# A decoder block on eight cores: VectorE adds the causal mask while it copies a map's scores, in a new order of all steps

## The chip, the cores and the metric

The kernel runs as one program on the 8 cores of one Trainium2 chip. Each core owns 64 of the 512 tokens as queries, and all of them compute keys and values of the whole sequence for themselves, so that nothing is exchanged. The metric is the device time in microseconds (us) of the slowest core.

## The reference

```python
h = rms_norm(x, norm_g[l]); z = h @ w_in[l]            # x: (1, 512, 1024)
# A: 4 heads, two softmax maps each, 64 wide
sc = einsum('bhmqd,bhmkd->bhmqk', qb, k) * scale
p = softmax(where(key_pos <= qpos, sc, -1e30)); w = p[:, :, 0] - lam * p[:, :, 1]
# B: compressed / selected / sliding-window attention with the same queries, gated; with 8 blocks and
#    top-16 every block is selected, so selected (S) and window (W) are causal maps over all keys
# C: trailing means over 2/4/8/16 positions, a small matmul per group
g = sigmoid(mg); merged = g[0] * ya + g[1] * yb + g[2] * yc
x = x + merged @ w_out[l]
```

## The kernel before

**Tiles.** Scores are computed for 12 "maps" of 128 rows (two half-maps or two groups of 64 queries) by 512 keys: four of branch A (`sc 0` to `sc 3`), four selected (`sc 4` to `sc 7`) and four window maps (`sc 8` to `sc 11`). A map of A has a PSUM bank of its own; the eight maps of B share one bank (`B_SC`), one after the other. Keys and queries are kept in two parts (hi and lo), and a product takes three matmuls (`three`, lines 1095 to 1097).

**A map's steps.** `sc` is the product on PE and, before the change, a fourth matmul that adds the mask (line 1210). `mx` is the row maximum on DVE (line 911) and the exponential on ACT (line 690), which writes one of two buffers of `Pr`. `ps` scales the row (lines 920, 921), `pt` transposes or folds it on PE, `ptd` copies that out. Map n uses `Pr[n % 2]`, so it needs `pt` of map n-2 done. In the order of time the B maps come first, so map number 0 of `pt_jobs` is `sc 4`. Before that, buffer 0 holds `diag`, which `rrow` reads.

**Work around the maps.** `kv sw k`, `kv ak k` and `cmp k` are key/value products over one eighth (`sw`, `ak`) or one quarter (`cmp`) of the model width, 12 matmuls of 512 columns each, in banks 0 to 3. `split c k` makes hi (ACT) and lo (DVE, `lo_done`) of a weight block. `own NAME` multiplies one 1 MB item of weights with the core's own tokens. `ownh` and `osum` are the norm of the own tokens (squares on ACT, sums on GpSimd, a small matmul on PE), `kd`, `ks`, `kn`, `ktr`, `ktd` copy, square, normalise and transpose a tile of keys, `qs`, `qn`, `qtr`, `qtd` do so for queries.

**Weights.** `STREAM` lists the items in the order in which SP loads them, into 7 ring slots and 2 more. SP is one queue in order: item n waits until item n-7 is used (n-9 late in the stream). For an item of `cmp` or `ak`, "used" means that DVE has split its last block (line 470).

```python
469                if c in KV:
470                        sp.wait_ge(lo_done, unit(c, 4 * int(was.split(".")[1]) + 3) + 1)
```

**Order.** `SCHEDULE` is one written list of steps. Every engine goes through it and does its own part of each step, in that order, and waits for semaphores only. A step that is late on one engine holds all that stands behind it on that engine.

**The pool stretch.** `drain cu` (ACT, line 680) copies U out of PSUM, `pool` (line 1263) needs it. `cpt` on ACT (line 708) writes `PTc`, which `pv 2` (line 1243) reads, and `ktd ak 3` (line 642) makes the hi part of A's last key tile.

**The tail.** `wx` (64 matmuls), `av`, then `oas`, `oan` (a chain ACT, DVE, GpSimd, DVE), `otr` (transpose on PE), `otd` (ACT copies it into `oA`, line 722), `wb0` reads `oA`, `wb1` and `wb2` do not. Then merges, `mtr`, `wo`, `final`.

Of the kernel before, what the change touches and what calls it, by code (L numbers as in the profile page):

```python
# [23 lines left out]
SCHEDULE = """
    x 0, split sw 0, x 1, split sw 1, x 2, split sw 2, kv sw 0, split sw 3, x 3, x 4, kv sw 1, split sw 4, split sw 5, x 5, x 6, kv sw 2,
    split sw 6, x 7, ssq 0, kv sw 3, split sw 7, kv sw 4, ssum 0, kv sw 5, ownh, own bq.0, own bq.1, ssum 1, ssq 1, osum, bbg, consts, sums,
    kv sw 6, qs bq, drain bbg, kv sw 7, kd sw 0, ks sw 0, own ag.0, qn bq, kd sw 1, ks sw 1, kn sw 0, kd sw 2, kd sw 3, qtr bq, ks sw 2,
    qtd bq, own ag.1, split cmp 0, own aq.0, kn sw 1, ks sw 3, ktr sw 0, kn sw 2, own aq.1, own bg.0, kn sw 3, drain ag, ktd sw 0, ktr sw 1,  # L30
    rdiag, split cmp 1, cmp 0, split cmp 2, split cmp 3, ktd sw 1, qs aq, sc 4, rrow, qn aq, gates, mx 4, split ak 0, own bg.1, qtr aq, ps 4,
    cmp 1, cmp 2, split ak 1, cmp 3, sc 5, own cg.0, pt 4, gate ag, drain bg, kv ak 0, split ak 2, sc 6, qtd aq, cmpd 0, cmpd 1, gate bg,
    own cg.1, own mg0.0, mx 5, ps 5, pt 5, split ak 3, kv ak 1, ptd 4, mx 6, split ak 4, sc 7, ptd 5, ps 6, xb 0, pt 6, drain cg, own mg0.1,
    ptd 6, gtr bg, mx 7, split ak 5, gate cg, kv ak 2, xb 1, sc 8, kv ak 3, own mg0.2, ps 7, mx 8, split ak 6, own ph.0, pt 7, own mg0.3,
    sc 9, kv ak 4, sc 10, split ak 7, ps 8, mx 9, drain mg0, ptd 7, ps 9, pt 8, mx 10, pv 0, own ph.1, sc 11, ps 10, kv ak 5, pt 9, own ph.2,
    ptd 8, mx 11, pt 10, ptd 9, own ph.3, ps 11, pt 11, ptd 10, drain ph, kv ak 6, ptd 11, kv ak 7, kd ak 0, ks ak 0, kd ak 1, own mg1.0,
    kd ak 2, htr, drain pv0, own mg1.1, ks ak 1, late, phi2, kd ak 3, pv 1, own mg1.2, kn ak 0, kctr, own mg1.3, ktr ak 0, kn ak 1, drain mg1,
    ks ak 2, ktr ak 1, ktd ak 0, xn, csc, kn ak 2, ktd ak 1, own cu.0, ktr ak 2, ks ak 3, cps, own cu.1, kn ak 3, drain pv1, ktd ak 2,
    ktr ak 3, drain cu, cpt, ktd ak 3, pool, drain pool, pv 2, gtr cg, drain pv2, cw, sc 0, mx 0, sc 1, mx 1, drain cw, sc 2, own mg2.0, ps 0,
    own mg2.1, pt 0, mx 2, ps 1, ptd 0, sc 3, pt 1, ps 2, mx 3, pt 2, own mg2.2, ps 3, ptd 1, pt 3, ptd 2, own mg2.3, ptd 3, wx 0, wxd 0,  # L40
    wx 1, wxd 1, wx 2, wxd 2, wx 3, drain mg2, wx 4, wx 5, wxd 3, wx 6, wxd 4, wx 7, wxd 5, wxd 6, wxd 7, own av.0, own av.1, oas, oan,
    own wb2.0, own wb2.1, otr, otd, merge 2, own wb1.0, own wb0.0, merge1 0, merge0 0, own wb1.1, mtr 0, merge1 1, own wb0.1, merge0 1,
    own wo.0, mtr 1, own wo.1, own wo.2, final 0, own wo.3, final 1
"""


# [3 lines left out]
def hybrid_trunk(nc, xh, swh, xs_a, xs_b, wst, misc_in, late_in, xr_in, xn_in, out):  # L50
# [78 lines left out]
    with ctx:  # L129
        def sem(name):  # L130
            return ctx.enter_context(nc.semaphore(name))
# [430 lines left out]
        def _(act):  # L562
# [4 lines left out]
            for step in steps:  # L567
                kind, a = step[0], step[1]
# [115 lines left out]
                elif kind == "mx":  # L684
                    job = ("sc", a)
                    act.wait_ge(maxed, sc_jobs.index(job) + 1)
                    n = pt_jobs.index(("pt", a))
                    if n >= 2:
                        wait_pt_made(act, pt_jobs[n - 2])
                    act.activation(Pr[:, n % 2, :], map_bank(a), ACT.Exp, bias=negmax[:, n % 2:n % 2 + 1],  # L690
                                   accum_out=rowsum[:, n % 2:n % 2 + 1]).then_inc(exped, 1)
# [673 lines left out]
```

## Time and profile before

| | before |
|---|---|
| time, median of 3 runs | 202.55 us (202.19 to 203.41) |
| time of the profiled execution | 202.77 us |
| its span, slowest core (6) | 201.2 us |
| spans of the 8 cores | 199.7 to 201.2 us |
| mean granted TensorE clock | 1.000 on four cores, 0.989 to 0.991 on four |

The page counts, for each engine, the time in which an instruction of it runs; the chain of waits goes back from the last instruction through whatever released each one. An instruction's start minus the one before is its pitch, which for pipelined matmuls is shorter than its duration.

### The profile page before, as it was taken

What the parts mean: (1) busy time and instruction counts of PE and PEld (TensorE: products, weight loads), DVE (VectorE), ACT (ScalarE), POOL (GpSimd) and SP (SyncE); (2) the same over time, 40 slices, a digit from 0 to 9 for tenths busy, and PEclk for the clock granted to TensorE, in tenths of its full rate; (3) what the DMA queues carried; (4) which work ended last, traced back from release to release, by engine and by line L of the source; (5) the groups of instructions that cost most, each with busy time, mean ns of one, the idle gap of its engine ahead of it and who ended that gap; (6) DMA issues with size and microseconds to landing.
All of it is one profiled execution on the core that took longest, in us unless ns stands there. A gap on an engine that the chain in (4) does not pass through costs nothing.

```text
span 201.2 us, 3595 instructions; the slowest of 8 cores (199.7 to 201.2 us)
## 1 busy us (share of the span) xinstructions
PE 192.4 (96%) x1154; PEld 129.5 (64%) x1154; DVE 81.3 (40%) x169; ACT 68.7 (34%) x145; POOL 32.5 (16%) x53
## 2 busy tenths in 40 slices
PE   7999879999999999999999999999999999998993
PEld 7778658666768666574667674464647488865661
DVE  0376785257655766143131202266364300004401
ACT  4347900485135344331230435431632013200000
POOL 6100562472200050000000007143000000010000
PEclk9999998899999999999999999999999999999999
DMA  6999999999999907921999998999999999119802
GB/s 146 243 307 314 348 322 334 334 321 348 331 324 329 344 36 223 288 117 29 296 278 348 331 335 301 290 295 319 331 317 359 324 345 371 73 21 308 300 3 52
DMA packets 8258, 53.51 MB, mean 266 GB/s; under 512 B 944, under 2 KB 1200, under 8 KB 2224
## 3 DMA queue, kind: packets, MB, share of 16 engines
q1 hardware_dynamic: 7504, 50.39, 77.1%
q10 hardware_dynamic: 736, 2.88, 4.5%
q8 instruction: 10, 0.16, 0.3%
q14 instruction: 8, 0.07, 0.1%
HBM read 53.01 MB, written 0.26 MB: 265 GB/s over the span
## 4 chain that ended last, share of the span: by engine, by line
PE 80%; DMA 11%; SPq 2%; issue 2%; ACT 1%; DVE 1%; POOL 0%; DVEq 0%; ACTq 0%; POOLq 0%
PE PS L1087 11%; DMA ring<-wst 11%; PE PS L1031 8%; PE PS L1095 8%; PE PS L1097 8%; PE PS L1096 8%; PE PS L1255 7%; PE PS L1103 4%; PE PS L1063 4%; PE PS L1036 4%; PE PS L1040 3%; PE PS L1225 2%; PE PS L1238 2%; PE PS L1050 2%; PE PS L1070 2%; PE PS L1081 2%
## 5 line engine op out<-in xcount | busy, mean ns | idle before, releaser
L1031 PE MATMUL PS<-ring,ho 128*64 128x256 f32 x160 | 19.0, 384 | 2.3 <-DMA ring<-wst 1.8
L1087 PE MATMUL PS<-ring,ho 128*64 128x512 f32 x88 | 21.0, 601 | 0.0
L1095 PE MATMUL PS<-kv_hi,hT_hi 128*128 128x512 f32 x48 | 20.5, 426 | 0.0
L502 POOL TENSOR_SCALAR st<-st 128x4 f32<-128x4 f32 (+3 forms) x12 | 3.2, 267 | 105.9 <-DVE st L827 63.1
L1096 PE MATMUL PS<-kv_lo,hT_hi 128*128 128x512 f32 x48 | 19.6, 409 | 0.0
L1097 PE MATMUL PS<-kv_hi,hT_lo 128*128 128x512 f32 x48 | 19.6, 409 | 0.0
L690 ACT ACTIVATE Pr<-PS,st 128x512 f32<-128x512 f32 x12 | 8.2, 688 | 29.3 <-DVE st L911 19.9
L1031 PEld LDWEIGHTS PS<-ring,ho 128*64 128x64 f32 x160 | 11.4, 136 | 9.2 <-issue 5.1
L503 POOL TENSOR_TENSOR st<-st,half_pow 128x4 f32<-128x4 f32 (+3 forms) x12 | 14.0, 1168 | 1.8
L1255 PE MATMUL PS<-WT,xn_sb 128*128 128x256 f32 x64 | 14.1, 381 | 0.0
L1255 PEld LDWEIGHTS PS<-WT,xn_sb 128*128 128x128 f32 x64 | 12.1, 190 | 2.4 <-issue 0.8
L911 DVE TENSOR_REDUCE st<-PS 128x1 f32<-128x512 f32 x12 | 8.3, 689 | 12.7 <-PE PS L1210 12.3
L759 DVE TENSOR_TENSOR kv_lo<-ring,kv_hi 128x512 fp32r<-128x512 f32 x12 | 8.1, 690 | 11.2 <-ACT kv_hi L583 11.1
L1087 PEld LDWEIGHTS PS<-ring,ho 128*64 128x64 f32 x88 | 5.6, 136 | 8.7 <-issue 8.3
L1097 PEld LDWEIGHTS PS<-kv_hi,hT_lo 128*128 128x128 f32 x48 | 9.4, 196 | 2.3
L1095 PEld LDWEIGHTS PS<-kv_hi,hT_hi 128*128 128x128 f32 x48 | 9.5, 198 | 2.0
L1096 PEld LDWEIGHTS PS<-kv_lo,hT_hi 128*128 128x128 f32 x48 | 9.3, 194 | 2.1
L765 DVE SCALAR_TENSOR_TENSOR hT_lo<-head,hT_hi 128x512 fp32r<-128x512 f32 x8 | 6.0, 750 | 10.8 <-ACT hT_hi L573 10.8
L624 ACT ACTIVATE PHT<-PS,head 128x256 f32<-128x256 f32 x8 | 3.8, 474 | 14.7 <-PE PS L1255 14.7
L827 DVE TENSOR_REDUCE st<-sqk 128x4 f32<-128x256 f32 (+1 forms) x10 | 5.2, 523 | 8.8 <-ACT sqk L616 8.7
L573 ACT ACTIVATE hT_hi<-head 128x512 fp32r<-128x512 f32 x8 | 5.8, 719 | 7.7 <-DMA head<-xs_a 3.6
L926 DVE TENSOR_REDUCE st<-sqk 128x2 f32<-128x256 f32 x1 | 0.4, 420 | 19.7 <-ACT sqk L636 19.7
(234 smaller groups left out, 336.0 us busy)
## 6 DMA issues: line engine op xcount, KB each, us to landing
ring<-wst SPq DMA_DIRECT2D x39, 1024.0 KB, 13.9
more<-wst SPq DMA_DIRECT2D x4, 1024.0 KB, 13.4
head<-xs_b SPq DMA_DIRECT2D x2, 1024.0 KB, 13.3
xn_sb<-xn ACTq DMA_DIRECT2D x2, 1024.0 KB, 15.2
head<-xs_a SPq DMA_DIRECT2D x3, 512.0 KB, 8.6
misc_sb<-misc SPq DMA_DIRECT2D x1, 928.0 KB, 17.3
late_sb<-late ACTq DMA_DIRECT2D x1, 384.0 KB, 9.9
head<-xh SPq DMA_DIRECT2D x1, 280.0 KB, 2.9
```

The costliest lines, as they stand in the source:

```text
L503: return pool.tensor_tensor(dst, dst, half_pow[0:dst.shape[0], :].broadcast_to(list(dst.shape)), ALU.pow)
L690: act.activation(Pr[:, n % 2, :], map_bank(a), ACT.Exp, bias=negmax[:, n % 2:n % 2 + 1], accum_out=rowsum[:, n % 2:n % 2 + 1]).then_inc(ex ...
L759: return dve.tensor_tensor(dst, src, hi.bitcast(F32), ALU.subtract)
L911: dve.tensor_reduce(negmax[:, n % 2:n % 2 + 1], map_bank(a), AX.X, ALU.max, negate=True).then_inc(maxed, 1)
L1031: ins = pe.matmul(bank[rows_(m), 0:HB], ho[:, k, HALO:QH], w[:, o:o + HB], start=k == 0, stop=k == NK - 1)
L1036: ins = pe.matmul(bank[rows_(m), 0:HID], X[:, l, m, :], w[:, o:o + HID], start=l == 0, stop=l == LP - 1)
L1063: ins = pe.matmul(half_bank(c, i)[rows_(n), :], oT[int(c[2])][:, k, :], wk[:, o:o + HB], start=k == 0, stop=k == 3)
L1087: ins = pe.matmul(bank[rows_(n), :], ho[:, k, HALO:QH], w[:, o:o + BW], start=k == 0, stop=k == NK - 1)
L1095: pe.matmul(o, s[0], m[0], start=start, stop=False)
L1096: pe.matmul(o, s[0], m[1], start=False, stop=False)
L1097: return pe.matmul(o, s[1], m[0], start=False, stop=stop)
L1255: ins = pe.matmul(wx_bank(a), xn[:, t, a * P:(a + 1) * P], WT[:, t, :, :].rearrange("p h q -> p (h q)"), start=t == 0, stop=t == NT - 1)
```

## The change

The mask matmul goes. In `mx` DVE now adds the mask to the scores while it copies them from PSUM into `Pr` (semaphore `masked`), then takes the row maximum from `Pr`; ACT's exponential reads and writes `Pr`. The next map's product on PE waits for `masked`, not for the exponential. The wait for `Pr` to be free moves from ACT to DVE. `csc` keeps its own mask matmul.

```diff
 # PE, sc
-                            pe.wait_ge(exped, shared[-1] + 1)
+                            if sc_jobs[shared[-1]][0] == "csc": ...
+                            else: pe.wait_ge(masked, ...)
-                    three(map_bank(a), (Q_hi[:, uq, :], Q_lo[:, uq, :]), k, True, False)
-                    pe.matmul(map_bank(a), identb[:, :], mask[:, :], start=False, stop=True).then_inc(scores, 1)
+                    three(map_bank(a), (Q_hi[:, uq, :], Q_lo[:, uq, :]), k, True, True).then_inc(scores, 1)
 # DVE, mx
-                    dve.tensor_reduce(negmax[:, n % 2:n % 2 + 1], map_bank(a), AX.X, ALU.max, negate=True).then_inc(maxed, 1)
+                    if n >= 2:
+                        wait_pt_made(dve, pt_jobs[n - 2])
+                    elif n == 0:
+                        wait_tr_made(dve, ("rrow", 0))
+                    dve.tensor_tensor(Pr[:, n % 2, :], map_bank(a), mask[:, :], ALU.add).then_inc(masked, 1)
+                    dve.wait_ge(masked, n + 1)
+                    dve.tensor_reduce(negmax[:, n % 2:n % 2 + 1], Pr[:, n % 2, :], AX.X, ALU.max, negate=True).then_inc(maxed, 1)
 # ACT, mx
-                    if n >= 2:
-                        wait_pt_made(act, pt_jobs[n - 2])
-                    act.activation(Pr[:, n % 2, :], map_bank(a), ACT.Exp, ...
+                    act.activation(Pr[:, n % 2, :], Pr[:, n % 2, :], ACT.Exp, ...
```

`STREAM` and `SCHEDULE` are written anew. Their parts that matter here:

```diff
 STREAM
-sw.0 sw.1 bq.0 bq.1 ag.0 ag.1 aq.0 cmp.0 aq.1 bg.0 bg.1 ak.0 cg.0 cg.1 ak.1 mg0.0 mg0.1 mg0.2 ph.0 mg0.3
+sw.0 sw.1 bq.0 bq.1 ag.0 cmp.0 ag.1 aq.0 bg.0 aq.1 bg.1 ak.0 cg.0 cg.1 mg0.0 mg0.1 mg0.2 mg0.3 ak.1 ph.0
 ...
-mg2.3 av.0 av.1 wb2.0 wb2.1
+mg2.3 wb2.0 av.0 av.1 wb2.1
 SCHEDULE, head
-split sw 2, kv sw 0, split sw 3, x 3, x 4, kv sw 1, split sw 4, split sw 5, x 5, ...
+split sw 2, split sw 3, split sw 4, kv sw 0, x 3, split sw 5, x 4, kv sw 1, x 5, ...
-kv sw 5, ownh, own bq.0, own bq.1, ssum 1, ssq 1, osum, bbg, consts, sums, kv sw 6, qs bq, drain bbg,
-kv sw 7, kd sw 0, ks sw 0, own ag.0, qn bq, ...
+own bq.0, ssum 0, ssq 0, ownh, ssum 1, osum, own bq.1, ssq 1, consts, sums, qs bq, bbg, kv sw 6, qn bq,
+kv sw 7, kd sw 0, ks sw 0, ... own ag.0, own ag.1, qtr bq, own aq.0, cmp 0, own bg.0, ktr sw 0, own aq.1,
 SCHEDULE, around cmp
-ktd sw 0, ktr sw 1, rdiag, split cmp 1, cmp 0, split cmp 2, split cmp 3, ktd sw 1, qs aq, sc 4, ...
+own bg.1, ktr sw 1, cmp 1, ktd sw 1, sc 4, gates, split cmp 3, rrow, cmp 2, mx 4, sc 5, drain bg, qn aq,
+split ak 0, split ak 1, qtr aq, ps 4, qtd aq, cmp 3, own cg.0, mx 5, pt 4, split ak 2, ps 5, sc 6, own cg.1,
+own mg0.0, mx 6, kv ak 0, ptd 4, cmpd 0, cmpd 1, split ak 3, ...
 SCHEDULE, pool stretch and A's maps
-drain cu, cpt, ktd ak 3, pool, drain pool, pv 2, gtr cg, drain pv2, cw, sc 0, mx 0, sc 1, mx 1, ...
+drain cu, ktd ak 3, cpt, pool, drain pool, pv 2, gtr cg, drain pv2, sc 0, mx 0, sc 1, sc 2, mx 1, ps 0,
+sc 3, cw, own mg2.0, pt 0, drain cw, ptd 0, ps 1, mx 2, mx 3, own mg2.1, pt 1, own mg2.2, ps 2, ps 3,
+ptd 1, own mg2.3, pt 2, pt 3, drain mg2, ptd 2, ptd 3, own wb2.0, wx 0, ...
 SCHEDULE, tail
-own av.1, oas, oan, own wb2.0, own wb2.1, otr, otd, merge 2, own wb1.0, own wb0.0, merge1 0, ...
+own av.1, own wb2.1, own wb1.0, oas, oan, merge 2, otr, merge1 0, otd, own wb0.0, merge0 0, ...
```

## Rows read from the trace of the kernel before

**Rows 1.** The page: busy share of PE, granted clock in 40 slices, bytes moved.
```profile
PE 192.4 (96%) x1154; PEld 129.5 (64%) x1154; DVE 81.3 (40%) x169; ACT 68.7 (34%) x145; POOL 32.5 (16%) x53
...
PEclk9999998899999999999999999999999999999999
...
GB/s 146 243 307 314 348 322 334 334 321 348 331 324 329 344 36 223 288 117 29 296 278 348 331 335 301 290 295 319 331 317 359 324 345 371 73 21 308 300 3 52
```

**Rows 2.** Waits of PE over the whole span: total us, times, longest.
```profile
PE PS L1031 <- DMA ring<-wst: 1.8, 2, 1.4
...
PE PS L1031 <- DVEq L846: 0.5, 1, 0.5
...
PE PS L1263 <- ACT U L680: 0.5, 1, 0.5
```

**Rows 3.** Chain that ended last, in order of time: start us, us, what.
```profile
34.34 0.43 PE PS L1097
...
67.17 0.23 PE PS L1210
67.40 1.88 PE PS L1031 x16
69.28 0.59 PE PS L1103 x4
69.87 0.23 PE PS L1095
```

**Rows 4.** Instruction groups by form: busy us, mean ns | idle before, releasers.
```profile
L911 DVE TENSOR_REDUCE st<-PS 128x1 f32<-128x512 f32 x12 | 8.3, 689 | 12.7 <-PE PS L1210 12.3 <-DVE zbg L882 0.3 <-DVE G L878 0.2
...
L759 DVE TENSOR_TENSOR KA_lo<-PS,KA_hi 128x512 fp32r<-128x512 f32 x4 | 2.8, 692 | 3.7 <-ACT KA_hi L642 3.3 <-DVE oB L899 0.3
...
L827 DVE TENSOR_REDUCE st<-sqk 128x8 f32<-128x512 f32 x4 | 2.7, 682 | 5.1 <-ACT sqk L616 5.1
```

**Rows 5.** Timeline of PE, 25 to 33 us: own bq.0, own bq.1, kv sw 6.
```profile
25.89 1.95 PE L1031 MATMUL PS<-ring,ho 128*64 128x256 f32 x16 [1.38 <-DMA ring<-wst]
28.26 1.95 PE L1031 MATMUL PS<-ring,ho 128*64 128x256 f32 x16 [0.43 <-DMA ring<-wst]
...
32.70 0.48 PE L1095 MATMUL PS<-kv_hi,hT_hi 128*128 128x512 f32 x1
```

**Rows 6.** Timeline of GpSimd: the last sum before osum.
```profile
27.33 1.30 POOL L516 TENSOR_TENSOR sso<-sqo 128x64 f32<-128x64 f32 x1
```

**Rows 7.** Timeline of DVE and its wait at the gates, 56 to 58 us.
```profile
56.59 0.17 DVE L877 TENSOR_SCALAR G<-G 128x12 f32<-128x12 f32 x1 [0.27 <-DVE zqa L848]
...
57.21 0.69 DVE L911 TENSOR_REDUCE st<-PS 128x1 f32<-128x512 f32 x1 [0.18 <-DVE G L878]
```

**Rows 8.** Core 6, three weight loads issued from 74.6 us: issue to landing.
```profile
DMA to landing us min/median/max: 7.4/10.3/12.0
```

**Rows 9.** Core 6, first three loads issued from 92.6 us: issue to landing.
```profile
DMA to landing us min/median/max: 6.7/10.3/15.2
```

**Rows 10.** Core 0, first three loads issued from 91.7 us: issue to landing.
```profile
DMA to landing us min/median/max: 4.8/7.9/11.1
```

**Rows 11.** Timeline of ACT, pool stretch: PTc copies, hi of A's last key tile.
```profile
142.31 1.11 ACT L708 ACTIVATE T<-PS 32x128 f32<-32x128 f32 x4
143.44 0.60 ACT L642 ACTIVATE KA_hi<-PS 128x512 fp32r<-128x512 f32 x1
```

**Rows 12.** Timeline of all engines, pool stretch: PE's pool and pv 2.
```profile
142.64 1.08 PE L1263 MATMUL PS<-late_sb,U 80*128 80x64 f32 x8 [0.48 <-ACT U L680]
...
143.65 0.65 PE L1243 MATMUL PS<-T 128*64 128x256 f32 x4
```

**Rows 13.** Timeline of PE, tail: otr, then wb1.0.
```profile
182.48 0.41 PE L1103 MATMUL PS<-ident,zag 128*128 128x128 f32 x2 [0.49 <-DVEq L936]
182.93 1.95 PE L1063 MATMUL PS<-ring,oBg 128*64 128x256 f32 x16
```

**Rows 14.** Timeline of ACT, tail: otd.
```profile
183.04 0.38 ACT L722 ACTIVATE oA<-PS 128x256 f32<-128x256 f32 x1 [3.94 <-PE PS L1103]
```

More of the change, by code:

```diff
@@ L16 @@
 WINDOWS = (2, 4, 8, 16)
-STREAM = """sw.0 sw.1 bq.0 bq.1 ag.0 ag.1 aq.0 cmp.0 aq.1 bg.0 bg.1 ak.0 cg.0 cg.1 ak.1 mg0.0 mg0.1 mg0.2 ph.0 mg0.3 ph.1 ph.2 ph.3 mg1.0
-    mg1.1 mg1.2 mg1.3 cu.0 cu.1 mg2.0 mg2.1 mg2.2 mg2.3 av.0 av.1 wb2.0 wb2.1 wb1.0 wb0.0 wb1.1 wb0.1 wo.0 wo.1 wo.2 wo.3""".split()
+STREAM = """sw.0 sw.1 bq.0 bq.1 ag.0 cmp.0 ag.1 aq.0 bg.0 aq.1 bg.1 ak.0 cg.0 cg.1 mg0.0 mg0.1 mg0.2 mg0.3 ak.1 ph.0 ph.1 ph.2 ph.3 mg1.0
+    mg1.1 mg1.2 mg1.3 cu.0 cu.1 mg2.0 mg2.1 mg2.2 mg2.3 wb2.0 av.0 av.1 wb2.1 wb1.0 wb0.0 wb1.1 wb0.1 wo.0 wo.1 wo.2 wo.3""".split()
 ITEM = 2048
@@ L26 @@
 SCHEDULE = """
[L27 to L42, printed above, removed]
@@ L43 @@
-    own wo.0, mtr 1, own wo.1, own wo.2, final 0, own wo.3, final 1
+    x 0, split sw 0, x 1, split sw 1, x 2, split sw 2, split sw 3, split sw 4, kv sw 0, x 3, split sw 5, x 4, kv sw 1, x 5, kv sw 2, x 6,
+    kv sw 3, split sw 6, kv sw 4, kv sw 5, x 7, split sw 7, own bq.0, ssum 0, ssq 0, ownh, ssum 1, osum, own bq.1, ssq 1, consts, sums, qs bq,
+    bbg, kv sw 6, qn bq, kv sw 7, kd sw 0, ks sw 0, split cmp 0, kd sw 1, kd sw 2, ks sw 1, split cmp 1, rdiag, drain bbg, kn sw 0, own ag.0,
+    own ag.1, ks sw 2, qtr bq, own aq.0, cmp 0, drain ag, own bg.0, qtd bq, kn sw 1, ktr sw 0, gate ag, kd sw 3, kn sw 2, ks sw 3, kn sw 3,
@@ new lines @@
+    ktd sw 0, split cmp 2, own aq.1, qs aq, own bg.1, ktr sw 1, cmp 1, ktd sw 1, sc 4, gates, split cmp 3, rrow, cmp 2, mx 4, sc 5, drain bg,
+    qn aq, split ak 0, split ak 1, qtr aq, ps 4, qtd aq, cmp 3, own cg.0, mx 5, pt 4, split ak 2, ps 5, sc 6, own cg.1, own mg0.0, mx 6,
+    kv ak 0, ptd 4, cmpd 0, cmpd 1, split ak 3, sc 7, kv ak 1, kv ak 2, gate bg, ps 6, gtr bg, own mg0.1, pt 5, ptd 5, own mg0.2, xb 0, xb 1,
+    sc 8, pt 6, mx 7, split ak 4, mx 8, drain cg, own mg0.3, kv ak 3, ptd 6, ps 7, sc 9, pt 7, ptd 7, mx 9, ps 8, kv ak 4, sc 10, own ph.0,
@@ new lines @@
+    split ak 5, pt 8, drain mg0, pv 0, sc 11, split ak 6, split ak 7, mx 10, ptd 8, kv ak 5, ps 9, pt 9, mx 11, ps 10, gate cg, ptd 9,
+    own ph.1, own ph.2, pt 10, own ph.3, ps 11, ptd 10, kv ak 6, drain ph, pt 11, ptd 11, kv ak 7, drain pv0, kd ak 0, own mg1.0, late,
+    kd ak 1, ks ak 0, htr, ks ak 1, own mg1.1, kn ak 0, phi2, kn ak 1, kd ak 2, kd ak 3, pv 1, ks ak 2, xn, own mg1.2, kctr, ks ak 3,
+    own mg1.3, drain mg1, ktr ak 0, kn ak 2, ktr ak 1, csc, ktr ak 2, ktd ak 0, own cu.0, kn ak 3, drain pv1, ktd ak 1, own cu.1, cps,
@@ new lines @@
+    ktd ak 2, ktr ak 3, drain cu, ktd ak 3, cpt, pool, drain pool, pv 2, gtr cg, drain pv2, sc 0, mx 0, sc 1, sc 2, mx 1, ps 0, sc 3, cw,
+    own mg2.0, pt 0, drain cw, ptd 0, ps 1, mx 2, mx 3, own mg2.1, pt 1, own mg2.2, ps 2, ps 3, ptd 1, own mg2.3, pt 2, pt 3, drain mg2,
+    ptd 2, ptd 3, own wb2.0, wx 0, wx 1, wx 2, wxd 0, wx 3, wx 4, wxd 1, wx 5, wxd 2, wx 6, wxd 3, wx 7, wxd 4, wxd 5, wxd 6, wxd 7, own av.0,
+    own av.1, own wb2.1, own wb1.0, oas, oan, merge 2, otr, merge1 0, otd, own wb0.0, merge0 0, own wb1.1, mtr 0, own wb0.1, merge1 1,
@@ L44 @@
+    own wo.0, merge0 1, mtr 1, own wo.1, own wo.2, own wo.3, final 0, final 1
 """
@@ L265, in hybrid_trunk @@
         q_normed, lam_s, lam_e, fac_done = sem("q_normed"), sem("lam_s"), sem("lam_e"), sem("fac_done")
-        ak_tr, ak_hi, ak_free, fold_made, fold_done = (sem(n) for n in ("ak_tr", "ak_hi", "ak_free", "fold_made", "fold_done"))
+        ak_tr, ak_hi, ak_free, fold_made, fold_done, masked = (sem(n) for n in ("ak_tr", "ak_hi", "ak_free", "fold_made", "fold_done", "masked"))
         scores, maxed, exped, scaled = sem("scores"), sem("maxed"), sem("exped"), sem("scaled")
@@ L687, in _ @@
                     n = pt_jobs.index(("pt", a))
[L688 to L690 removed]
+                    act.activation(Pr[:, n % 2, :], Pr[:, n % 2, :], ACT.Exp, bias=negmax[:, n % 2:n % 2 + 1],
                                    accum_out=rowsum[:, n % 2:n % 2 + 1]).then_inc(exped, 1)
@@ L1203, in _ @@
                         if shared:
-                            pe.wait_ge(exped, shared[-1] + 1)
+                            if sc_jobs[shared[-1]][0] == "csc":
+                                pe.wait_ge(maxed, shared[-1] + 1)
+                            else:
+                                pe.wait_ge(masked, [j for j, s in enumerate(sc_jobs) if s[0] == "sc"].index(shared[-1]) + 1)
                         wait_tr_drained(pe, ("ktr", "sw", 1))
@@ L1208, in _ @@
                     k = [v[:, uk, :] for v in ((KA_hi, KA_lo) if u == "A" else (KB_hi, KB_lo))]
-                    three(map_bank(a), (Q_hi[:, uq, :], Q_lo[:, uq, :]), k, True, False)
-                    pe.matmul(map_bank(a), identb[:, :], mask[:, :], start=False, stop=True).then_inc(scores, 1)
+                    three(map_bank(a), (Q_hi[:, uq, :], Q_lo[:, uq, :]), k, True, True).then_inc(scores, 1)
                 elif kind == "csc":
-                    pe.wait_ge(exped, sc_jobs.index(step))
+                    pe.wait_ge(masked, len([s for s in sc_jobs[:sc_jobs.index(step)] if s[0] == "sc"]))
                     wait_tr_drained(pe, ("kctr", 0))
```

## The prediction

> **What bounds the kernel now.** I read the page first. PE is busy in 96% of the span and DVE in 40% [rows 1], so the question is whether PE is really the limit or only counted as busy. The waits of PE answer it: 1.8 us for weights at the first two items (bq.0, bq.1), 0.5 us for the bank of bq, 0.5 us at `pool` [rows 2], about as much at `otr` [rows 13], and nothing else over 0.4 us between 28 and 178 us. The chain of waits is PE's own work in order [rows 3]. So from `kv sw 6` on, every microsecond of PE work that goes is a microsecond won, and every new wait of PE is one lost. Weights arrive at 320 to 350 GB/s through the first third, then DMA has holes (36, 29, 21 GB/s slices) [rows 1]: over the whole kernel it has slack, at a single item it need not have any.
>
> **The mask matmul.** The chain gives 0.23 us to line 1210 [rows 3]; 12 of them are 2.80 us, all on PE and all on the path. This is the whole possible gain of the first part.
>
> **What replaces it.** DVE gets 12 additions of 128x512 with one operand in PSUM. The nearest row is the subtraction that makes A's low keys, 692 ns; the maximum now reads SBUF, whose nearest row (128x512 from `sqk`) is 682 ns, against 689 ns from PSUM [rows 4]. So 12 x 0.69 = 8.3 us of DVE work, and each map's own path gets about 0.8 us longer. Cover: DVE is idle 60% of the time, and between a map's `sc` and its `pt` PE has at least one `own` (1.88 us) or `kv` unit (12 x 0.23 = 2.80 us) [rows 3]. I walked the new order map by map. For B the next `sc` waits only for the addition, 0.9 us after the scores, and is always at least one block later. The tightest place is A: counted from the start of `sc 0`, ps 1 ends at 8.3 us (it stands behind `ptd 0` on DVE), and PE wants `pt 1` at 8.7; `ps 3` ends at 13.4 and `pt 3` is wanted at 14.6. Price 0, at worst 0.5. The exponential now reads SBUF; even a tenth of its time more is inside these margins. If the addition took 1.3 us instead of 0.69 (the bound above), `pt 1` would wait about 0.3.
>
> **The head.** PE did bq.0, waited, did bq.1 at 28.26 and reached `kv sw 6` at 32.70 [rows 5]. Now `osum` stands between bq.0 and bq.1, and it needs GpSimd's last sum, which ends at 27.33 + 1.30 = 28.63 [rows 6]. bq.0 ends at about 27.85; PE idles 0.9, does `osum` (0.45) and starts bq.1 at about 29.2, 0.95 late; as `osum` is then already done, `kv sw 6` is 0.5 late. The other way, `qn bq` moves ahead of `ks sw 0` on DVE, so the 0.5 us for bq's bank at ag.0 [rows 2] disappears. At the very front `split sw 4` waits on ACT for data of 15.3 us and holds `x 3` back by 3 us, so `kv sw 3` starts some 0.8 us late; but PE waited 1.4 us for bq.0 [rows 5], which hides it. GpSimd and DVE now overlap more (`ssum` starts a microsecond earlier); where they overlap, sums are slower, and up to 1 us more can be lost. I take +0.4, range -0.1 to +0.9.
>
> **Weights behind `cmp`.** This is the part that I trust least. cmp.0 moves to place 5 of the stream, so cg.0 (place 12) takes its slot, and SP may not issue it until DVE has split `cmp 3`; cg.1, mg0.0 and all behind it wait in the same queue. `split cmp 3` now stands behind `ktd sw 1` and `gates`. With R the end of `ktr sw 1`: ACT's copy to R + 0.7, DVE's low part 0.69 to R + 1.45, the gates with their waits 0.9 to R + 2.3 (from 56.59 less its 0.27 of idle time to 57.21 [rows 7]), the split 0.69: issue at R + 3.1. ak.0, the load before, landed some 5 us earlier, so DMA runs dry. PE then does from R: cmp 1, sc 4, rrow, cmp 2, sc 5, qtr, cmp 3 (3 x 2.80 + 2 x 0.75 + 0.9 + 0.4 = 11.2), cg.0 (1.88), pt 4 (0.59), sc 6 (0.75), cg.1 (1.88), and wants mg0.0 at R + 16.3. So cg.0 has 8.1 us from issue to use, cg.1 10.9 from its own issue, mg0.0 12.4 (issues are 0.4 apart). After a dry stretch the first three loads took 7.4, 10.3 and 12.0 us [rows 8], 6.7, 10.3 and 15.2 [rows 9], and on another core 4.8, 7.9 and 11.1 [rows 10]. So cg.0 and cg.1 make it, and mg0.0 is between 1.3 early and 2.8 late. Cores like core 6 end last, so their rows count: mean 13.6, 1.2 late. I take +0.8, range 0 to +2.8. The page HBM Reference of the Trainium skill (Specifications) says that two cores share an HBM domain and get about 358 GB/s each when both stream; the trace agrees roughly, with 320 to 350 GB/s in full slices [rows 1]. By that rate alone, as an estimate, three loads of 1 MB would need 8.8 us, and mg0.0 would be 3.6 us early with no wait at all; rows 9 show more than that.
>
> **The pool stretch.** ACT's order after U was PTc, then A's last hi tile; now it is the other way. PTc was written 142.31 to 143.42, `pv 2` started at 143.65 just behind `pool` [rows 11, 12]. With the 0.60 us copy ahead, PTc ends at about 143.95 and `pv 2` starts at about 144.2: +0.5. In exchange `sc 0` can start earlier, which PE doesn't need. `cw` moves behind `sc 3`, at no cost.
>
> **The tail.** wb2.0 moves from after `av` to before `wx`: the same 1.9 us of PE elsewhere. Behind `av` PE has wb2.1 and wb1.0 as cover for the chain to `otr`, as much as wb2.0 and wb2.1 before. But wb1.0 used to stand between `otr` and wb0.0 and covered `otd`. Now wb0.0 waits for ACT: `otr` ends at 182.9, ACT's copy runs 183.04 to 183.42 [rows 14], and PE starts some 0.25 us after such a release (pool starts 0.24 after U). So wb0.0 starts at 183.65 where PE went on at 182.93 [rows 13]: +0.7. wo.1 loads earlier than before, which nothing waited for.
>
> **Sum.** -2.8 (masks) + 0.4 (head) + 0.8 (mg0.0) + 0.5 (pv 2) + 0.7 (otd) = -0.4 us. The profiled execution has a span of 201.2 and 202.77 us in all; it stands 0.2 above the median of the runs. On the median, 202.55 - 0.4 = 202.1 us.
>
> **Rivals.**
> *The waits are small.* If mg0.0 lands as on core 0 and GpSimd is on time, the sum is -2.8 + 0 + 0 + 0.5 + 0.7 = -1.6: 201.0 us; if the two ordering waits are also half as long, -2.2: 200.3. For it: the other cores' landings [rows 10]. Against it: the slowest core counts.
> *Slower, by the queue behind cmp.* Without the mg0.0 term the sum is -1.2. So the kernel is slower than before as soon as mg0.0 lands more than 12.4 + 1.2 = 13.6 us after its issue. Rows 9 have 15.2: 2.8 us of wait, -1.2 + 2.8 = +1.6, 204.2 us. Rows 8 have 12.0 and speak against it.
> *The clock.* In the head of core 6 eight matmuls run at a pitch of 0.43 us instead of 0.23 [rows 3], the lower clock of 1.2 GHz against 2.4; the page has one such slice [rows 1]. It costs 8 x 0.2 = 1.6 us, and it follows the short waits and the tiny matmuls at 28 to 32 us. Four of eight cores have it. The new wait of 0.9 us before `osum` can bring it to the others, which does not matter, as the slowest core has it already, or lengthen it: +1.6, 203.7 us; or it goes away: the slowest core without it is 0.3 us shorter. The page TensorE: Matmul & The Clock Gate (Part 1) says that the lower clock is the default and that activity releases it, so more idle time in the head speaks for more of it; here four cores of eight drop after the same work.
> *No change in PE's time*, because the scores were not limited by PE: the chain contradicts it [rows 3].
>
> **Chances.** My forecast (-1.2 to +0.6 us) 0.50; small waits 0.25; queue behind cmp 0.17; clock 0.08. About 1% (2 us) is what a measurement of this kernel can tell from no change. Faster by that needs under 200.5: the lower half of the second case, 0.17 with what I may have missed. Slower by it needs over 204.6: the end of the third and fourth cases together, 0.10. Within: 0.73. The range for 8 in 10 goes from -2.3 to +1.7: 200.3 to 204.2 us. The forecast's own range is 201.3 to 203.2.
>
> **What would show it.** Right: no line 1210; 12 DVE additions near 0.69 us; no group of PE that grew; a wait of PE before `osum` near 28 us and none for bq's bank; on the late cores a wait at mg0.0 for `ring<-wst`, none on the early cores; 0.5 us at `pv 2` for ACT's `PTc`; 0.7 us at wb0.0 for `oA`. Wrong: waits of PE for `masked` or for `scaled` in the maps would say that the longer path per map does count, and I priced it at nothing; a total of PE waits under 1 us more than before would mean that the second case holds.

## The result and the profile after

| | before | after |
|---|---|---|
| median of 20 runs each, same chips | 202.54 us | 205.70 us |
| after / before, runs without slowed cores | | 1.013, 95% interval 1.0105 to 1.0154 |
| cores at a mean granted clock of 1.0 (profiled runs) | 199.7 to 200.9 us | 198.7 to 200.7 us |

The forecast was 202.1 us, no change, with a range up to 204.2. The kernel takes 205.70 us: the ratio says 1.3% slower, the two medians lie 3.2 us (1.6%) apart.

In part of the runs, whatever the kernel, two or more cores of a die (cores 0 to 3, or 4 to 7) have a lower clock over most of the kernel and take 209 us or more; comparisons below leave such disturbed runs out, or use the cores that are not slowed.

The page of the kernel after, from a run of 203.44 us, answers to [rows 1]: busy time of the engines, granted clock in 40 slices, bytes moved.

```profile
PE 190.1 (94%) x1142; PEld 127.8 (63%) x1142; DVE 90.2 (45%) x181; ACT 69.1 (34%) x145; POOL 34.4 (17%) x53
...
PEclk9999997999999999999999999999999999999999
...
GB/s 121 288 305 335 350 339 352 331 347 333 11 0 243 263 325 367 302 338 316 321 316 334 183 362 177 346 316 292 326 337 353 341 338 372 143 5 331 84 5 52
```

PE has 12 instructions and 2.3 us less, DVE 8.9 us more (the page shows the slowest core, 6 before and 0 after). The clock has one dip in the seventh slice. Slices 11 and 12 of the last line are new: 11 and 0 GB/s, the hole behind the late `split cmp 3`.

Groups of instructions, same kernel: busy us, mean ns of one | idle before. They answer to [rows 4].

```profile
L913 DVE TENSOR_TENSOR Pr<-PS,mask 128x512 f32<-128x512 f32 x12 | 8.3, 689 | 14.3 <-PE PS L1107 11.5
...
L915 DVE TENSOR_REDUCE st<-Pr 128x1 f32<-128x512 f32 x12 | 8.2, 686 | 1.3
```

Waits of PE on core 0, total, times, longest. They answer to [rows 2].

```profile
PE PS L1128 <- POOLq L517: 2.0, 1, 2.0
PE PS L1091 <- DMA ring<-wst: 1.6, 1, 1.6
...
PE PS L1067 <- ACT oA L720: 0.9, 1, 0.9
...
PE PS L1250 <- ACT T L706: 0.3, 1, 0.3
```

L1128 is `osum`, L1091 mg0.0, L1067 wb0.0, L1250 `pv 2`: the four waits that the prediction named, and no wait for `masked` or `scaled`. DVEq's wait for bq's bank [rows 2] is gone.

To see how well PE's work was forecast, here are windows of core 7 at a clock of 1.00 in both kernels, from bq.0 to ag.0, from there to `sc 0`, and from there to the end. The columns: length, busy us of PE, PEld (weight loads), DVE (VectorE), ACT (ScalarE) and POOL (GpSimd), then clock, DMA share and GB/s. Before:

```profile
25.44:39.11 13.67, 12.11 (x101) 9.31 (x101) 8.57 (x27) 3.36 (x11) 6.93 (x11) 1.00 0.99 332
39.11:143.95 104.84, 104.27 (x598) 65.42 (x599) 46.53 (x94) 41.02 (x94) 18.00 (x23) 1.00 0.87 289
143.95:199.66 55.71, 51.88 (x360) 34.97 (x359) 13.80 (x32) 9.30 (x23) 0.89 (x2) 1.00 0.64 213
```

After:

```profile
24.98:38.86 13.88, 12.07 (x102) 8.98 (x101) 7.11 (x26) 1.91 (x6) 6.81 (x9) 1.00 0.99 338
38.86:141.90 103.04, 101.89 (x584) 64.02 (x583) 52.41 (x103) 41.45 (x94) 19.57 (x24) 1.00 0.88 288
141.90:198.75 56.85, 51.92 (x364) 35.52 (x363) 16.84 (x37) 10.23 (x25) 0.89 (x2) 1.00 0.63 213
```

PE's busy time fell by 2.38 us over the three (168.26 to 165.88). Its idle time grew by 0.25, 0.58 and 1.10 us. With bq.0 starting 0.46 us earlier that is 199.66 - 198.75 = 0.91 us gained on this core, where the prediction gives 1.2 without mg0.0, which this core did not wait for. The earlier start is half of it and differs from core to core: bq.0 starts at 24.7 to 25.9 us on the eight cores before and at 24.9 to 26.2 after.

The largest part of what made the kernel slower is on another core, and in other runs than this one. A second run of the same kernel, 205.86 us, has it. Span and mean granted clock of its cores:

```profile
core 1: 198.8 us, clock 1.000
core 2: 198.9 us, clock 1.000
core 3: 202.1 us, clock 0.992
...
core 6: 199.0 us, clock 1.000
core 7: 204.3 us, clock 0.975
```

Core 7 in that run, in windows with the same columns:

```profile
24.00:26.00 2.00, 2.00 (x15) 1.22 (x15) 1.63 (x3) 1.10 (x1) 1.71 (x3) 1.00 1.03 340
26.00:30.40 4.40, 2.50 (x24) 1.61 (x22) 2.66 (x6) 0.00 (x0) 2.67 (x3) 1.00 1.00 335
30.40:40.60 10.20, 10.20 (x62) 8.06 (x57) 3.70 (x18) 0.48 (x2) 3.43 (x5) 0.50 1.00 333
40.60:48.00 7.40, 7.40 (x52) 4.92 (x52) 2.64 (x5) 4.99 (x14) 2.97 (x4) 1.00 1.01 339
```

PE idles 1.9 us before `osum`, and from 30.4 us it has 1.2 GHz for 10.2 us. That costs half of it, 5.1 us: 199 + 5.1 = 204.1. In the kernel before the stretch of core 6 whose first matmul [rows 3] shows is 3.4 us long, worth 1.7:

```profile
33.70:37.10 3.40, 3.40 (x9) 2.62 (x8) 1.68 (x10) 0.75 (x3) 1.11 (x2) 0.50 0.99 318
```

The slowest of eight cores is the time, so one core with 10.2 us is enough. How often a run has one (a core at a mean clock near 0.975 and over 203 us):

| kernel | runs | with such a core | median span of cores at a mean clock of 0.997 or more |
|---|---|---|---|
| after, three sets | 20, 7, 7 | 15, 6, 6 | 199.0, 199.1, 199.65 us |
| before, beside the second and third set | 17, 26 | 0, 0 | 199.7, 200.4 us |

Four undisturbed runs of the first set have no such core. They take 203.41 to 204.44 us, where the 15 with one have a median of 205.88. So the long stretch accounts for about 2.1 of the 3.2 us (median of all 19: 205.64, of the four: 203.53). About 1 us is left without it. The run of 203.44 us shows where it can come from: its slowest core, core 0 with 201.9 us, has both 3.4 us at half clock, as core 6 had before (201.2 us), and the wait of 1.6 us for mg0.0.

### The profile page after: what moved, and what is told of

It is laid out like the page before. It is cut to its first block, busy times and chain, and to the rows that moved or that the text cites. A ratio compares the mean times of both kernels' runs of the same rounds, so it can differ in the third digit from the quotient of the medians.

```text
span 201.9 us, 3596 instructions; the slowest of 8 cores (198.7 to 201.9 us)
## 1 busy us (share of the span) xinstructions
PE 190.1 (94%) x1142; PEld 127.8 (63%) x1142; DVE 90.2 (45%) x181; ACT 69.1 (34%) x145; POOL 34.4 (17%) x53
## 4 chain that ended last, share of the span: by engine, by line
PE 73%; DMA 12%; ACT 3%; issue 3%; POOL 3%; SPq 1%; DVE 1%; DVEq 0%; ACTq 0%; POOLq 0%
PE PS L1091 11%; PE PS L1035 7%; PE PS L1099 7%; PE PS L1262 7%; DMA ring<-wst 7%; PE PS L1101 6%; PE PS L1100 6%; DMA head<-xs_b 5%; PE PS L1107 4%; PE PS L1040 4%; PE PS L1044 3%; PE PS L1067 3%; PE PS L1232 2%; PE PS L1245 2%; PE PS L1054 2%
## 5 line engine op out<-in xcount | busy, mean ns | idle before, releaser
L1091 PE MATMUL PS<-ring,ho 128*64 128x512 f32 x88 | 21.3, 603 | 1.6 <-DMA ring<-wst 1.6
L502 POOL TENSOR_SCALAR st<-st 128x4 f32<-128x4 f32 (+3 forms) x12 | 4.1, 344 | 101.7 <-DVE st L825 54.9
L1035 PE MATMUL PS<-ring,ho 128*64 128x256 f32 x160 | 20.6, 406 | 0.4 <-DMA ring<-wst 0.4
L1099 PE MATMUL PS<-kv_hi,hT_hi 128*128 128x512 f32 x48 | 19.5, 407 | 0.0
L1100 PE MATMUL PS<-kv_lo,hT_hi 128*128 128x512 f32 x48 | 19.0, 395 | 0.0
L1101 PE MATMUL PS<-kv_hi,hT_lo 128*128 128x512 f32 x48 | 19.0, 395 | 0.0
L688 ACT ACTIVATE Pr<-Pr,st 128x512 f32<-128x512 f32 x12 | 8.7, 724 | 27.0 <-DVE st L915 27.0
L913 DVE TENSOR_TENSOR Pr<-PS,mask 128x512 f32<-128x512 f32 x12 | 8.3, 689 | 14.3 <-PE PS L1107 11.5
L757 DVE TENSOR_TENSOR kv_lo<-ring,kv_hi 128x512 fp32r<-128x512 f32 x12 | 8.7, 736 | 9.2 <-ACT kv_hi L583 8.9
L1091 PEld LDWEIGHTS PS<-ring,ho 128*64 128x64 f32 x88 | 5.5, 136 | 9.7 <-issue 9.3
L1099 PEld LDWEIGHTS PS<-kv_hi,hT_hi 128*128 128x128 f32 x48 | 9.0, 188 | 3.9 <-issue 2.0
L915 DVE TENSOR_REDUCE st<-Pr 128x1 f32<-128x512 f32 x12 | 8.2, 686 | 1.3
```

What stands on the lines that cost most here:

```text
L688: act.activation(Pr[:, n % 2, :], Pr[:, n % 2, :], ACT.Exp, bias=negmax[:, n % 2:n % 2 + 1], accum_out=rowsum[:, n % 2:n % 2 + 1]).then_in ...
L757: return dve.tensor_tensor(dst, src, hi.bitcast(F32), ALU.subtract)
L913: dve.tensor_tensor(Pr[:, n % 2, :], map_bank(a), mask[:, :], ALU.add).then_inc(masked, 1)
L915: dve.tensor_reduce(negmax[:, n % 2:n % 2 + 1], Pr[:, n % 2, :], AX.X, ALU.max, negate=True).then_inc(maxed, 1)
L1035: ins = pe.matmul(bank[rows_(m), 0:HB], ho[:, k, HALO:QH], w[:, o:o + HB], start=k == 0, stop=k == NK - 1)
L1091: ins = pe.matmul(bank[rows_(n), :], ho[:, k, HALO:QH], w[:, o:o + BW], start=k == 0, stop=k == NK - 1)
```

## Experiments

Two theories at the start. **C, the clock:** the gap of PE before `osum` brings the longer stretch at half clock. **W, the waits:** the new waits (osum, mg0.0, wb0.0) are on the path and larger than priced.

### 1. Parts of the head, on a chip with a lower clock

On this chip the kernel before takes 210.74 us, and its cores show a granted clock of 0.81 over long stretches from 14 us on, whatever the kernel. The changed kernel itself was not run here, so the times of these four say little; their traces say more.

**e1: osum back behind bq.1**

```diff
-own bq.0, ssum 0, ssq 0, ownh, ssum 1, osum, own bq.1, ssq 1, consts
+own bq.0, ssum 0, ssq 0, ownh, ssum 1, own bq.1, osum, ssq 1, consts
```

> The changed kernel, with osum again behind own bq.1 on PE (nothing else moves). Theory C (the clock): the 1.5 to 2.6 us in which PE idles between bq.0 and osum are what lets the TensorE clock drop for long in one core or another of nearly every execution (mean clock 0.975, span about 204), and that core sets the time. Without that gap the long drops go: about 201.0 to 201.5 us, some 1% below the kernel before, slowest cores at clock 0.99 as before the change. Theory W (waits only: the head's wait, mg0.0, pv 2 and otd simply add up to more than the mask saves): the gap is worth at most its own 1 to 1.5 us, so 204 us or more, and cores at clock 0.975 stay.

Measured 209.74 us (208.66 to 210.64). All eight cores have a stretch of 3.4 to 6.8 us at half clock, now at 33 to 36 us. The kernel before took 210.74 us (208.67 to 212.40), so this is 0.5% under it, where theory C wanted 1% and shorter stretches: it was missed. Theory W can't be judged without the changed kernel beside it.

**e2: 18 useless 128x128 matmuls while PE waits for osum**

```diff
 elif kind == "osum":
+    for _ in range(18):
+        pe.matmul(tr_bank[:, 0:P], ones[:, :], ones[:, :], start=True, stop=True)
     pe.wait_ge(sso_done, 1)
```

> The changed kernel, with 18 useless 128x128 matmuls on PE ahead of osum, about 2 us of work, in the place where PE idles for GpSimd's sum. Its output is unchanged. Theory C: PE is no longer idle there, the clock drops less often and for shorter, so MORE work makes the kernel faster: 202 to 203.5 us instead of 205.7, with few or no cores at clock 0.975. Theory W: the same time or a few tenths more, 205.7 to 206, since osum starts no earlier.

Measured 209.53 us, and no core has a stretch at half clock in its head. The 18 took 4.9 us on core 0, and `osum` started at 32.5 us or later, over 3 us behind the end of GpSimd's last sum on every core (28.5 to 29.4 us); still the kernel is not slower than e1.

**e3: the kernel before, with osum ahead of bq.1**

> The kernel before, with the mask matmuls and its old order, in which osum alone is put between own bq.0 and own bq.1. Theory C: the idle time of PE at 28 us appears here too, and with it cores at clock 0.975: 205 to 208 us (the kernel before 202.5). Theory W: only the longer wait counts, +0.5 to +1.0 us: 203.0 to 203.5 us, with the clocks of before.

Measured 210.77 us against 210.74: nothing. The trace says why it is no test of the gap before `osum`: GpSimd was ready there, so that wait was 0.4 us at most, and the gap went to `sums` (L1130). Waits of PE, core 1:

```profile
PE PS L1130 <- DVEq L778: 1.8, 1, 1.8
PE PS L1124 <- POOLq L517: 0.4, 1, 0.4
```

Seven of eight cores then have half clock from 33 to 35 us on; in the kernel before, on another chip, four of eight have.

**e4: the mask edit alone, in the old order of all engines**

> The mask added by DVE, with the stream and the order of the kernel before: the first part of the change alone. The 12 matmuls of 0.23 us are worth 2.8 us if no map's longer path shows: 199.7 us. If the path shows (the addition and the maximum one after the other before the exponential), PE waits for scaled or masked in A's four maps and the gain is 1 to 2 us: 200.5 to 201.5 us. Theory C and W agree here, as the head is that of before.

Measured 212.55 us (210.91 to 215.50), 0.9% over the kernel before (the ranges overlap), where a gain of 1 to 2.8 us was expected. Core 2 needs 18.3 us from `sc 0` to `wx 0` where it needed 15.4. Waits of PE there:

```profile
PE PS L1232 <- DVE Pr L925: 2.0, 2, 1.7
```

In the old order `pt` comes before its scaled map is there; behind that wait every core has 3.4 to 6.8 us at half clock near 155 us. The new order hides the longer path per map, as the prediction's walk through the maps said.

### 2. The gap filled, on a chip that grants the full clock

**e0: the changed kernel again**

> The changed kernel as it is, beside the kernel before on the same chip, for the granted clock of every core in every run. Theory C (the clock sets the slowest core): the cores without a dip are 1.0 to 1.5 us shorter than those of the kernel before, and in most runs one core or more has a mean clock about 0.015 lower than its neighbours and a span 4 to 5 us longer; the kernel is slower than before or equal although most of its cores are faster. Theory W (waits of PE alone): all cores are longer than those of the kernel before, at the same clock.

Measured 205.86 and 206.18 us in the two runs without a disturbed die, 6 of 7 with a core near 0.975 (table above).

**e9: nine of the useless matmuls instead of 18**

> The changed kernel with 9 useless 128x128 matmuls ahead of osum (18 records at a pitch of 0.11 to 0.13 us, about 2.2 us), half of those of e2_fill, which took 4.9 us in place of a gap of 2.3. Output unchanged. In e2_fill no core had a stretch of half clock near 30 us in the profiled execution, in e1_osum_back all eight had. Theory C: most of these stretches go here too, and osum starts no later than in the changed kernel: 2 to 4 us less than the changed kernel on the same chip. Theory W: nothing changes, or +0.3 us.

Measured, seven undisturbed runs: 202.43 to 204.83 us, median 202.80, 1.0028 of the kernel before (0.9987 to 1.0069), and in none of 14 runs a core near 0.975. The timeline of PE on core 7:

```profile
24.91 1.95 PE L1035 MATMUL PS<-ring,ho 128*64 128x256 f32 x16
26.79 2.27 PE L1127 MATMUL PS<-ones 128*128 128x128 f32 x18
28.90 0.29 PE L1130 MATMUL PS<-ones,sso 128*128 128x2 f32 x2
```

Matmuls that compute nothing, in time that was idle, bring the kernel 3 us down. Theory W can't give that: every wait but the one filled is still there, and `osum` starts no earlier (28.9 to 30.4 us on the six cores that are not slowed, 28.5 to 29.7 us in the changed kernel).

**e5: the new order alone, with the mask on PE**

> The new stream and order with the mask matmuls on PE as before: the second part of the change alone. If the parts simply add, it takes 2.8 us more than the changed kernel on every core: 12 mask matmuls of 0.23 us. If the new order is what makes the mask on DVE cheap (the mask alone in the old order gave PE new waits in A's maps, about 3 us between sc 0 and wx 0), order alone costs +2.8 us and mask alone costs too, and only the two together gain.

One undisturbed run, 207.72 us. Cores at a clock of 0.997 or more take 201.0 us, 1.9 more than those of the changed kernel beside it (199.1): the mask edit by itself is worth that in the new order, not the 2.8 expected. 5 of 8 runs have a core near 0.975; in the profiled one it is core 7, with 10.2 us at half clock from 30.7 us, behind a wait of 2.2 us for `osum`. So the order brings the clock's fall without the mask edit.

**e6: osum back, and split cmp 3 right behind split cmp 2**

> The changed kernel with osum behind own bq.1, and with split cmp 3 right behind split cmp 2, so that cg.0 and the loads behind it can be issued some 8 us earlier. Theory C and my prediction: the hole in DMA near 50 to 57 us closes and the wait at mg0.0 (0.3 to 1.6 us, by core) goes: 0.5 to 1.5 us less than e1_osum_back would take here. Rival: the wait only moves to the next item, and the time is that of the changed kernel within 0.3 us, less what osum gives.

Measured 225.55 to 229.48 us; all eight runs are disturbed, and nothing follows for the time. Its two edits come apart in e11 and e13.

### 3. The other waits, with the gap filled

The chip of this batch shows 0.81 in the head for every kernel (15 to 32 us).

**e11: e1 again**

> The changed kernel with only osum moved back behind bq.1, as in e1, now on a chip where all cores reach the higher clock. Theory C (the changed kernel loses its gain to the lower granted clock, which PE meets after idling 1.5 to 2.6 us between bq.0 and bq.1): that gap goes, bq.1 follows bq.0, PE still waits some 0.5 to 1 us later at sums or kv sw 6, and no core shows a stretch of 10.2 us at half clock; at most 3.4 us on some cores, as in the kernel before. Time 202.0 to 203.0 us, 2 to 3 us under the changed kernel's 205.7. Theory W (the time is set by waits of PE alone, the clock is the same with or without the gap): the gap is worth what it shortens, 0.5 to 1 us, and the time is 204.7 to 205.2.

Measured 207.58 us, 1.0211 of the kernel before (1.0172 to 1.0250). Theory C as I had put it, with the gap before `osum` as the one cause, falls, and so does the 204.7 to 205.2 of theory W. Seven of eight cores have half clock from 33 to 36 us on, two of them for 6.8 us. Waits of PE, core 1:

```profile
PE PS L1134 <- DVEq L805: 1.1, 1, 1.1
```

and windows of the same core:

```profile
28.57:33.10 4.53, 3.39 (x28) 2.63 (x28) 1.34 (x8) 0.00 (x0) 1.26 (x2) 0.98 1.00 344
33.10:39.90 6.80, 6.80 (x46) 5.70 (x46) 3.08 (x15) 0.48 (x2) 2.70 (x4) 0.50 1.01 334
```

L1134 is `sums`. In the kernel before `bbg` stands ahead of it and fills this wait; here `bbg` stands behind. So one gap went and another came, and the half clock is at that one. In all seven runs the lowest mean clock of a core is 0.962 or less; beside it, the kernel before has 0.969 or more in 28 of 29.

**e13: the nine matmuls, and split cmp 3 early**

```diff
-ktd sw 0, split cmp 2, own aq.1, ... sc 4, gates, split cmp 3, rrow
+ktd sw 0, split cmp 2, split cmp 3, own aq.1, ... sc 4, gates, rrow
```

> The changed kernel with two edits: the nine idle-time matmuls ahead of osum (as in e9, where fast runs were at 202.4 to 203.5), and split cmp 3 moved right behind split cmp 2, so that SP may issue cg.0 about 2 us earlier. With the clock held up by the nine matmuls, the 0.5 to 1.6 us that PE waits for mg0.0 on the late cores should go: theory Q (that wait counts as I priced it, +0.8) expects e9 less 0.8, 201.7 us, and no wait of PE for the ring at mg0.0. The rival, that the hole in the DMA is then met one item later (mg0.1 or kv ak) expects the same time as e9, 202.6.

Measured 202.80 to 207.18 us in 12 runs, 1.0026 of the kernel before (0.9988 to 1.0064). The six runs over 204 us have cores near 0.97 that come in pairs (4 and 5, or 6 and 7), unlike the single cores of the changed kernel. From ag.0 to mg0.0 every core takes 31.2 us, where the changed kernel takes 31.2 to 32.9: the wait for mg0.0 is gone. The matmuls at a clock of 0.81 end late, and `osum` starts at 30.2 to 31.2 us, where the changed kernel on a full clock has 28.5 to 29.7, which hides the gain. Read again in e15.

**e10: e13, with cpt and the tail as they were**

> e13 and, on top, the other two places where I priced a new wait put back as they were before: cpt ahead of ktd ak 3 (pv 2 waited 0.3 us on PE, priced 0.5), and the tail with wb2.0 behind av and wb1.0 between otr and wb0.0 (wb0.0 waited 0.9 to 1.0, priced 0.7). If every term is on the path that sets the end, this is e13 less 1.2 us: 200.5 us, that is 2.0 under the kernel before. If the tail's wait only moves to another place (merge or oas late, as DVE has the same work left), it is e13 less 0.3: 201.4.

Measured 1.0053 (1.0022 to 1.0085), where 1.2 us or 0.3 us less than e13 was expected: no gain, and rather a loss, though the intervals of the two overlap. Waits of PE, core 0:

```profile
PE PS L1264 <- DVE WT L870: 0.8, 1, 0.8
PE PS L1099 <- DVE KA_lo L757: 0.5, 1, 0.5
```

The 0.3 at `pv 2` became 0.5 at `sc 0`, and the 0.9 at wb0.0 became 0.8 at `wx 0`, which wb2.0 had covered. Three cores also fell to half clock at 144 us, behind the new wait of 0.5 us. So this way of undoing them wins nothing: two other waits of the same size took their place.

**e12: the kernel before, with five of the matmuls ahead of bq.0**

> The kernel before with five useless matmuls of 128x128 ahead of its wait for bq.0 (1.4 us long, 5 x 0.27 = 1.35 us of matmul). It asks whether the kernel before would gain from the same aid. Its half-clock stretch comes at 32.6 us, 5 us behind bq.1, and not right behind the wait for bq.0. If activity at 24 to 26 us is what counts, the stretch of 3.4 us (1.7 us lost) goes on the cores that have it: 201.0 us. If the tiny matmuls at 28 to 32 us bring it, nothing changes: 202.5 us.

Measured 1.0010 (0.9989 to 1.0032), so nothing changes. Its wait ahead of bq.0 is not what brings its stretch at 33 us: five cores still have it.

### 4. The whole head put back

What was open: any PE gap ahead of the small matmuls of the head, or only the one before `osum`. These four ran on one chip, at full clock in the head.

**e16: the changed kernel, third time**

> The changed kernel itself, for comparison on this chip. If the chip lets all cores reach the higher clock: 205 to 206 us with one or more cores at a mean clock of 0.975 (10.2 us at half clock) in most runs. On a chip whose cores show 0.81 in the head for all kernels the same stretch comes on top.

Measured 206.57, 207.22 and 207.31 us in the three undisturbed runs; the ratio, from the first two, is 1.0178 (1.0145 to 1.0211).

**e14: PE's order from bq.0 to kv sw 6 as before**

```diff
-own bq.0, ssum 0, ssq 0, ownh, ssum 1, osum, own bq.1, ssq 1, consts, sums, qs bq, bbg, kv sw 6
+own bq.0, ssum 0, ssq 0, ownh, ssum 1, own bq.1, ssq 1, osum, bbg, consts, sums, qs bq, kv sw 6
```

> The changed kernel with PE's order of the kernel before from bq.0 to kv sw 6: bq.0, bq.1, osum, bbg, consts, sums, so that bq.1 fills the wait for GpSimd's sum and bbg fills the wait ahead of sums. Theory G (any idle gap of over 1 us in the stretch of 27 to 33 us brings the half clock): no gap over 0.5 us is left there, the half clock is met as in the kernel before, at most 3.4 us on some cores, none with 6.8 or 10.2 us; slowest core 201 us, time 201.7 to 202.7, 3 to 4 us under the changed kernel on the same chip. Theory O (only the gap between bq.0 and bq.1 counts): the same as e11 against the changed kernel. Theory S (the stretch follows the small matmuls at 28 to 33 us in whatever order): half clock as long as in the changed kernel, time within 1 us of it.

Measured 1.0001 (0.9974 to 1.0029), from seven runs with a median of 203.35 us, 3.5 us under e16. Two more undisturbed runs, 205.49 and 205.98 us, are not in it: one core of each is near 0.983 and 204 us. With them the median is 203.55. Between 25.5 and 34 us PE waits for nothing but weights at bq.0 and bq.1 (up to 1.2 us), in no core for `osum` or `sums`. No core of 12 runs is near 0.975; in the profiled run two have 3.4 us at half clock. Theory G holds for the long stretch, but a mean clock of 0.983 is what 6.8 us at half clock would give (an estimate: 3.4 of 201 us lost), and G had expected none of those; the kernel before has such cores as well, in 5 of its 26 runs here (0.980 to 0.983). On the slowest core the rest is the weights behind `cmp`. Its largest wait, and mg0.0's load from issue to landing:

```profile
PE PS L1091 <- DMA ring<-wst: 1.9, 1, 1.9
```

```profile
DMA to landing us min/median/max: 14.5/14.5/14.5
```

**e15: e14, with split cmp 3 early**

> e14 and split cmp 3 right behind split cmp 2, which took the wait for mg0.0 from all cores in e13 (31.2 us from ag.0 to mg0.0 on every core, 31.2 to 33 in the changed kernel). If the wait counts on the slowest core, e14 less 0.5 to 1.0 us: 201.0 to 201.8 us. If the slowest core is one without the wait, the same as e14. Under G this is the kernel that gives the change's gain: about 1 us under the kernel before.

Measured 202.22 us, 201.61 to 203.33, ratio 0.9947 (0.9926 to 0.9969): the fastest kernel of the study, 0.5% under the kernel before and 1.1 us under e14. Its cores:

```profile
core 0: 199.5 us, clock 1.000
core 1: 200.1 us, clock 0.991
core 2: 200.5 us, clock 0.991
core 3: 199.2 us, clock 0.991
```

PE waits for mg0.0 on no core. Half clock is still there on five cores, for 3.4 us, as in the kernel before, and it doesn't need a wait. PE of core 2 is busy for 7.09 of the 7.34 us from bq.0 to the fall at 34.2 us; from 30.8 to 33.4 us of it stand the small matmuls of `osum`, `bbg` and `sums`.

```profile
26.86:34.20 7.34, 7.09 (x81) 5.38 (x81) 4.41 (x14) 0.00 (x0) 4.19 (x6) 1.00 1.00 334
34.20:37.60 3.40, 3.40 (x10) 2.64 (x9) 1.85 (x10) 0.47 (x2) 1.04 (x1) 0.50 1.01 333
```

**e17: e13 again**

> e13 on the chip of e14 to e16. Without stretches at 0.81 in the head the nine matmuls end with the wait for GpSimd's sum, so bq.1 starts 0.5 to 1 us earlier than in e13. Theory Q (the mg0.0 wait and the half clock both gone): 201.0 to 201.5 us and spans of all cores 199 to 200, the fastest of the four unless e15 shows no half clock either.

Measured, six undisturbed runs, 202.28 to 203.46 us, 0.9970 (0.9943 to 0.9998). Expected were 201.0 to 201.5 us. One core has half clock in the head (3.4 us), but at 199.5 to 201.8 us its cores are no faster than those of e15 (199.2 to 200.5): the matmuls keep the clock, and `osum` still stands behind GpSimd's sum.

## Why the prediction was wrong

**The step that failed** is the rival *the clock*, with a chance of 0.08 and a price of +1.6 us. The prediction saw that the wait before `osum` "can bring it to the others ... or lengthen it", and priced the longer stretch at 8 more matmuls. In the sum it stands at nothing. It became 10.2 us instead of 3.4, on at least one core in 15 of 20 runs. Against the slowest core of the kernel before, which loses 1.7 us to it, that is +3.4. With -1.2 for the rest and +0.8 for mg0.0 the sum would have been +3.0, or +3.5 with the -0.7 that the rest came to; measured were 205.70 - 202.54 = +3.2. The error has two parts. The stretch was priced as the one in the trace plus the same again, though nothing bounded its length. And the chance was small, though eight cores draw and the worst counts: 25 of the 160 cores of the first 20 runs are near 0.975, one in six, and that puts one into 15 runs of 20.

**The head, +0.4.** The wait before `osum` was put at 0.9 us; the cores have 0.4 to 2.6. GpSimd's last sum was no later than before (it ends at 28.2 to 29.5 us on the eight cores, 28.5 to 29.7 in the kernel before); what differed is when bq.0 starts, at 24.9 to 26.2 us. At a full clock this cost nothing: cores without half clock in the head reach ag.0 at 39.3 us on average before and at 39.1 after. So as work the term was too high, and what the same wait does to the clock was left to the rival.

**The mask matmuls, -2.8.** Right in the mechanism, high in size. The group is gone, PE is 2.4 us less busy on core 7, and e5 puts the edit at 1.9 us on cores at full clock. Where the rest of the 2.8 goes stays open. As forecast, the additions take 689 ns where [rows 4] gave 692. The waits in the maps, priced at nothing, are nothing; e4 shows 2.0 us of them in the old order.

**Weights behind cmp, +0.8 (0 to 2.8).** Right, and the range too: three of eight cores don't wait, five wait 0.5 to 1.6 us. mg0.0's load landed 10.5 us after issue on core 1, 13.4 on core 0 and 14.5 in e14; the waits are 0, 1.6 and 1.9. e15 against e14 gives 1.1 us on the slowest core. The rival *slower by the queue behind cmp* put its threshold at 13.6 us, and e14, without the long stretch, stands there: 14.5 us and no gain. The second and third load behind the dry stretch (cg.1 and mg0.0) on core 0 answer to [rows 8 to 10]:

```profile
DMA to landing us min/median/max: 10.4/11.9/13.4
```

The estimate of 8.8 us from the rate in the Trainium skill (HBM Reference, Specifications) is under all three landings of mg0.0.

**pv 2, +0.5, and otd, +0.7.** 0.3 and 0.9, both in their place. e10 adds what the prediction did not see: put back as they were, they leave waits of 0.5 and 0.8 elsewhere.

**The sum** of -1.2 without mg0.0 was -0.9 on core 7, and -0.6 and -0.75 by the medians of the cores at full clock in the table. The arithmetic of PE's order had the sign and over half of the size; what turned gain into loss is the clock. The Trainium skill's page TensorE: Matmul & The Clock Gate (Part 1) has the low clock as the default, which activity releases. The prediction cited it as speaking for more of the low clock, then let four of eight cores in one trace outweigh it. The runs agree with the page as to the long stretch: with the gap filled by useless matmuls (e9), or by `bq.1` and `bbg` (e14), no core of 26 runs has the mean clock near 0.975 that goes with it. The stretch of 3.4 us stays on core 2 of e15 with PE hardly idle ahead of it.
